# Recurrence gates as 64-channel blocks in four quarters of the TensorE array, with the queries placed between the last gates

**Profiler page.** The page is one execution under the profiler, slowest core; times in us unless marked ns, Lnnn a source line. Parts: engine busy times, 40 slices in busy tenths (PEclk is TensorE's granted clock), DMA queues, the critical chain, the costliest instruction groups (busy, mean ns, idle before and its releaser), DMA issues.

```text
span 604.3 us, 6409 instructions
## 1 busy us (share of the span) xinstructions
PE 554.6 (92%) x2358; PEld 298.7 (49%) x2358; DVE 298.7 (49%) x592; ACT 203.3 (34%) x372; POOL 103.3 (17%) x113
## 2 busy tenths in 40 slices
PE   0899999999999999999999999699999999999970
PEld 0445545554346665566545555464454454454430
DVE  0532646948303764021344455515765576666671
ACT  5422289972412201533411122210000543443440
POOL 3000000001501220000000000040232454453332
PEclk9999999999999999999999999769999999999995
DMA  7977664118537802600019511179999999999411
GB/s 278 387 239 205 207 203 145 36 35 285 183 124 187 283 1 73 193 0 1 1 26 390 211 69 70 70 241 398 398 364 361 349 331 358 348 324 337 165 49 47
DMA packets 74418, 120.44 MB, mean 199 GB/s; under 512 B 13890, under 2 KB 31635, under 8 KB 74387
## 3 DMA queue, kind: packets, MB, share of 16 engines
q1 hardware_dynamic: 63880, 104.23, 49.7%
q0 software_dynamic: 10368, 15.75, 7.3%
q10 hardware_dynamic: 138, 0.04, 0.0%
HBM read 115.51 MB, written 26.51 MB: 235 GB/s over the span
## 4 chain that ended last, share of the span: by engine, by line
PE 85%; ACT 4%; DVE 3%; issue 1%; DMA 1%; POOL 0%; POOLq 0%; DVEq 0%
PE ps L1104 25%; PE ms L1453 18%; PE ps L1386 12%; PE ps L1474 9%; PE ps L1179 6%; PE ps L1436 2%; PE ps L1124 2%; PE ps L1322 2%; PE ms L1124 1%; PE ps L1272 1%; PE ms L1357 1%; PE ps L1312 1%; PE ps L1291 1%; PE ms L1425 1%; DMA wring<-in_w_in_dram 1%
## 5 line engine op out<-in xcount | busy, mean ns | idle before, releaser
L1104 PE MATMUL ps<-r,wring 128*128 128x512 f32 (+1 forms) x512 | 143.7, 436 | 1.6 <-ACT mixT L897 0.9
L1104 PEld LDWEIGHTS ps<-r,wring 128*128 128x128 f32 x512 | 79.0, 191 | 67.3 <-issue 66.1
L1386 PE MATMUL ps<-wring,mixT 128*128 128x512 f32 x160 | 72.1, 599 | 0.5 <-DVE tmp L1865 0.5
L1453 PE MATMUL ms<-wring,tmp 128*128 128x512 f32 x128 | 57.7, 593 | 1.3 <-DVE tmp L2044 1.3
L684 POOL DMA_INDIRECT mixT<-h_rows,slot_tok x16 | 19.6, 1224 | 192.6 <-DVE slot_tok L1972 178.8
L1386 PEld LDWEIGHTS ps<-wring,mixT 128*128 128x128 f32 x160 | 29.2, 190 | 32.0 <-issue 31.3
L1453 PEld LDWEIGHTS ms<-wring,tmp 128*128 128x128 f32 x128 | 23.6, 190 | 27.9 <-issue 26.3
L1179 PE MATMUL ps<-wring,r 128*128 128x512 f32 x80 | 35.6, 598 | 0.5 <-issue 0.5
L1043 ACT ACTIVATE tmp<-ms 128x256 f32<-128x256 f32 x16 | 6.1, 384 | 88.6 <-PE ms L1453 88.6
L2079 DVE TENSOR_TENSOR tmp<-ps,tmp 128x512 f32<-128x512 f32 x32 | 22.1, 691 | 16.8 <-PE ps L1474 16.8
L1453 PE MATMUL ms<-r,tmp 128*128 128x512 f32 x64 | 30.1, 617 | 0.0
(11 more groups left out here) (318 smaller groups left out, 825.1 us busy)
## 6 DMA issues: line engine op xcount, KB each, us to landing
wring<-in_ada_w_dram SPq DMA_DIRECT2D x12, 2048.0 KB, 11.9
wring<-in_exp_w_dram SPq DMA_DIRECT2D x8, 2048.0 KB, 24.8
wring<-in_w_in_dram SPq DMA_DIRECT2D x16, 512.0 KB, 4.9
r<-in_exp_w_dram SPq DMA_DIRECT2D x4, 2048.0 KB, 22.5
wring<-in_exp_w_dram SPq DMA_DIRECT2D x8, 1024.0 KB, 18.8
tmp<-in_exp_w_dram SPq DMA_DIRECT2D x4, 2048.0 KB, 22.5
wring<-in_w_out_dram SPq DMA_DIRECT2D x2, 2048.0 KB, 12.3
vtok<-in_exp_w_dram SPq DMA_DIRECT2D x4, 1024.0 KB, 17.0
```

Of the source, the lines that this page charges most:

```text
L1104: i = mm(d, lhsT, r, start=first, stop=last)
L1386: i = mm(product(f"mx{t}")[:, half * 512:(half + 1) * 512], mixT[:, k, t * P:(t + 1) * P], w[:, k, :], start=(k == 0), stop=(k == KD - 1))
L1453: i = mm(ms[:, b, :], xgT[:, b, k, :], e13[u % 4][:, k, :], start=(k == 0), stop=(k == KD - 1))
```

**Timings so far.**

| what | before |
|---|---|
| median of 3 runs | 606.73 us (604.95 to 607.09) |
| profiled execution, its own time | 606.16 us |
| its span | 604.3 us |
| mean granted TensorE clock | 0.975 |
| TensorE matmul (PE) busy | 554.6 us (92%) |
| VectorE (DVE) busy | 298.7 us (49%) |
| ScalarE (ACT) busy | 203.3 us (34%) |
| GpSimd (POOL) busy | 103.3 us (17%) |
| chain that ended last | PE 85%; ACT 4%; DVE 3% |

**Reference program.**

```python
LRU_BLOCKS = 8
LRU_BS = LRU_W // LRU_BLOCKS            # 512 // 8 = 64
def rglru_scan(x, logit_r, logit_i, lam, h0, reverse):
    log_a = RGLRU_C * jax.nn.sigmoid(logit_r) * jax.nn.log_sigmoid(lam.astype(jnp.float32))
    a = jnp.exp(log_a)
    bterm = jnp.sqrt(-jnp.expm1(2.0 * log_a)) * jax.nn.sigmoid(logit_i) * x
...
    xb = xc.reshape(B, T, LRU_BLOCKS, LRU_BS)
    lr = jnp.einsum('btnc,sncd->sbtnd', xb, lru_wr.astype(f32)).reshape(2, B, T, LRU_W) \
        + lru_br.astype(f32)[:, None, None, :]
    li = jnp.einsum('btnc,sncd->sbtnd', xb, lru_wi.astype(f32)).reshape(2, B, T, LRU_W) \
        + lru_bi.astype(f32)[:, None, None, :]
```

**Modification.** Both gates of a tile and direction are made together, in two column parts (512, then 128). Each 128-channel product becomes two 64x64 matmuls per part. The first gate uses the two diagonal quarters of the array. The second uses the two others, so that its two halves land on each other's partitions; ScalarE puts them back with two Tanh instructions of 64 partitions each, in place of one of 128. Only the diagonal blocks of the weights are read, so the zeroing of `lruw` is dropped (a small memset stands in its place). The order of TensorE, of the ring and of ScalarE becomes k1, q0, gates of tile 2, q1, gates of tile 3, then ad6.

```diff
-        order += [(f"g{g}", "A") for g in range(4)] + turned(4, 5) + [("k1", "A")] + gates_order(2) + gates_order(3)
-        order += [("q0", "A"), ("q1", "A")] + adaln(6, 7)
+        order += [(f"g{g}", "A") for g in range(4)] + turned(4, 5) + [("k1", "A")]
+        order += [("q0", "A")] + gates_order(2) + [("q1", "A")] + gates_order(3) + adaln(6, 7)
...
-            nc.gpsimd.memset(lruw[:, :, :, :, :].rearrange("p w s c n -> p (w s c n)"), 0.0).then_inc(consts, 1)
+            nc.gpsimd.memset(zero[:, :], 0.0).then_inc(consts, 1)
...
-                        A(dst[:, 2 * (ch % 2) + s, :], ready(f"lr{ch}{s}{w}")[:, 0:N], ACT.Tanh, bias=hb[:, b:b + 1], scale=0.5) \
-                            .then_inc(took["A"], 1)
+                        src = ready(f"lr{ch}{s}{w}")[:, 0:N]
+                        if w == 0:
+                            A(dst[:, 2 * (ch % 2) + s, :], src, ACT.Tanh, bias=hb[:, b:b + 1], scale=0.5).then_inc(took["A"], 1)
+                            continue
+                        for h in range(2):
+                            rows_h, other = slice(h * LB, (h + 1) * LB), slice((1 - h) * LB, (2 - h) * LB)
+                            i = A(dst[rows_h, 2 * (ch % 2) + s, :], src[other, :], ACT.Tanh, bias=hb[rows_h, b:b + 1], scale=0.5)
+                        i.then_inc(took["A"], 1)
...
             take_k(1)
+            take_q(0)
             act.wait_ge(lru_done, 1)
             take_gates(2)
+            take_q(1)
             take_gates(3)
             decays(1)
             input_scales()
-            take_q(0)
-            take_q(1)
...
-                for w in range(2):
-                    wide(start(f"lr{ch}{s}{w}"), lruw[:, w, s, ch, :], xc[:, ch, :], True, True).then_inc(product_ready, 1)
+                dsts = [start(f"lr{ch}{s}{w}") for w in range(2)]
+                parts = (slice(0, NS), slice(NS, N))
+                for n, part in enumerate(parts):
+                    for w in range(2):
+                        for h in range(2):
+                            rows_h = slice(h * LB, (h + 1) * LB)
+                            o = (h if w == 0 else 1 - h) * LB
+                            i = mm(dsts[w][o:o + LB, part], lruw[rows_h, w, s, ch, rows_h], xc[rows_h, ch, part], start=True, stop=True)
+                        if n == len(parts) - 1:
+                            i.then_inc(product_ready, 1)
...
-            for ch in (2, 3):
-                gates(ch, 0)
-                gates(ch, 1)
-            wait_tile(pe, "qk", 0)
-            project("q0", weights("qk"), 0)
-            wait_tile(pe, "qk", 1)
-            project("q1", weights("qk"), P)
+            for n in range(2):
+                wait_tile(pe, "qk", n)
+                project(f"q{n}", weights("qk"), n * P)
+                gates(2 + n, 0)
+                gates(2 + n, 1)
```

**After the run.** The edit cost 2.5% of the run time.

The changed kernel takes 621.68 us (621.22 to 622.08) against 606.5 us before, a ratio of 1.0254 (95% interval 1.0233 to 1.0275): 15.2 us slower. The profiled execution took 621.22 us with a span of 619.5 us; TensorE's busy time fell from 554.6 to 551.6 us and ScalarE's rose from 203.3 to 209.7 us. The mean granted clock was 0.968 in the profiled execution and 0.962 in the three others, which took 621.59 to 622.08 us; what is read from the trace holds for the one execution.

The account below looks back on a forecast made before the run. TensorE was taken to bound the stretch from 57 to 186 us. Little of the 8.2 us saved on gates is kept, and stalls around v1 move all behind by 9 us: 606.7 + 9 = 615.7 us, range 610.0 to 619.5.

Parts of the forecast that it names:

- the main mechanism: Tiles 2 and 3: the new order moves VectorE's second recurrence by 17 us, ad8 waits, and all behind moves by 9 us.
- quarters overlap on TensorE: Gates on TensorE: a pair falls from 2.2 to about 1.15 us, 8.2 us less TensorE work, little of it kept.
- ScalarE then paces the gates: Gates: ScalarE's takes of a pair grow to 2.4 us and, with three ring buffers, pace them; gd stays near 85 us.
- VectorE's late take of aT6 holds ad8: Before ad8: VectorE takes aT6 near 165.5 us, so ad8 waits until about 165.7; TensorE stalls 8 us after v1.
- the granted clock: Behind the TensorE stall: a fall of the granted clock would add to the forecast time; no size was given.
- the rival that quarter matmuls are slow by themselves: Rival stated for the spare-matmul run: pairs of gates stay at 2.4 us, time at 612 to 615 us; no chance given.

**Why the prediction had the direction right and the size wrong.**

The forecast was 615.7 us (610.0 to 619.5), that is 9 us slower; measured were 621.68 us, 15.2 us slower. The direction and the main mechanism held, and the size missed the range by 2.2 us.

**The main cause is the order.** With the query projections q0 and q1 between the last gates, ScalarE can't finish the gates of tile 3 before q1 is through, so VectorE's second recurrence starts at 151.4 us instead of 129.9, and TensorE waits for in-order takes behind it. The order alone, with the old gates, cost 9.2 us (616.24 against 607.0). The quarters and the split takes alone, in the old order, cost 6.0 us (613.0 against 607.0). That the two give the 15.2 us of the whole doesn't split it cleanly: the 6.0 us hold up to 3.3 us of three pairs of gates at half clock (2.41 instead of 1.31 us each) and 2.0 us of q0 and q1 (19.44 instead of 17.47), and with the change the same pairs took 1.31 us and q0 and q1 ran at full clock. Nor do the 9.2 us confirm the 9 us of the forecast: they hold 1.6 us of half clock in two modulation products (5.20 instead of 3.57), which the forecast left out, and none of its quarters. That the figures meet is luck.

The dropped zeroing of `lruw` plays no visible part: in four other runs without it the first gates started at 62.5 to 63.4 us, and in the kernel before at 63.1. Why they start only at 64.1 us in the trace of the change stays open.

**That quarters overlap on TensorE: right.** A pair of gates, 2.18 us by the old price of 1.09 for each, took 1.25 to 1.31 us (forecast 1.15). Sixteen gates fell from about 17.4 to 10.2 us (eight pairs). The Trainium skill ("TensorEngine Tiling (Array Packing)", section PSUM Bottleneck) says that tiling speeds up TensorE but not the emptying of PSUM. This case agrees: a take of one gate stayed at 0.79 us, and the second gate's take doubled.

**That ScalarE then paces the gates: right, but a consequence was misread.** The forecast left gd, the product behind the gates of tiles 0 and 1, near 85 us, since ScalarE's row shifts gate it. Those shifts stand behind the very takes that grew: the last ended at 86.7 us, and gd came at 86.8 us after 2.60 us of idle time. In the old order, with the second gate taken by one Tanh (which leaves its halves exchanged), gd came at 84.7 us, and the kernel took 3.0 us less than with two.

**That VectorE's late take of aT6 holds ad8: right, and not all.** The modulation product ad8 needs the buffer that VectorE frees by taking aT6, after the second recurrence. ad8 waited 7.94 us (forecast 8) at 169.9 us (forecast 165.7; 3.3 us of the difference was already there when q0 ended). I named this as the only channel. With aT6 and aT7 taken in the middle of the recurrence, the kernel gained only 1.7 us (619.97), because the value product v2 then waited 4.8 us for ScalarE's take of v1, queued behind exponentials that need the differences after the recurrence. With both takes moved forward it took 613.27 us, 8.4 less than the change, and little more than with the old order put back (ratios to before 1.0115 and 1.0097): with the quarters in, these two waits carry nearly all that the order costs. Parallel waits with one late source hide each other; removing one doesn't price it.

**The step that failed is the term left out of the sum: the granted clock.** The forecast said that a fall of the clock "would add to it" and gave it 0 us. In the trace after, the half clock made gd take 3.64 instead of 2.40 us and ad8 with ad9 5.24 instead of 3.57, and g and k0 together lost 0.4: 3.3 us. Taken off the measured time, an estimate, that leaves 618.4 us, inside the range. Without it the lateness at v2, 14.9 us, would be 11.6. Of that 0.9 us came from the first 57 us of this one trace, 0.7 from gd, whose wait grew by more than the gates before it saved, and the other 10.0 from the stalls at the gates and the wait for ad8, where I had 9. In the old order the clock was even dearer: with the quarters the clock fell to half in the gates and a pair took 2.41 us, more than the 2.18 us of two full-array gates. Ten spare matmuls in the idle gaps kept it full and took the kernel from 613.0 to 608.11 us, from a ratio of 1.0097 to one of 1.0028. So the rival that quarter matmuls are slow by themselves is out: the same pairs took 1.31 us between spare matmuls. The Trainium skill ("TensorE: Matmul & The Clock Gate", Part 1) says that the throttled state, 1.2 GHz, is the default and activity releases it to 2.4. The rows agree: the clock went to 0.50 when TensorE turned its saved time into waiting, and stayed at 1.00 when it was kept busy.

**What remains open.** The trace of the change is one execution; the three others had a lower mean clock (0.962 against 0.968) and took 0.4 to 0.9 us longer, so their share of the clock may differ from the 3.3 us, which is read from its rows; no run kept the clock full in the new order. Whether it is the idle time that lowers the clock or also the light load of the quarter matmuls around it wasn't separated: the spare matmuls changed both. The costs overlap: one Tanh gave back 3.0 us and the kept clock 4.2 to 4.9, together more than the 6.0 to explain, and the two weren't run together. Whether quarters in the old order, one take per gate and a kept clock would be faster than before wasn't tried. The remaining 1.8 us of the kept-busy run may be q0's later start, at 122.5 instead of 120.1 us behind ScalarE's takes; this wasn't isolated.

**What to carry to other kernels.**

Before you shorten work on the busiest engine, ask which engine takes its results: if that one paces the stage, the saved time turns into idle time, and idle time can cost the clock of the work around it (here 4.2 to 4.9 us, given back by spare matmuls). When you move work in one in-order list, follow every list that it delays to each take that frees a shared buffer, and count all waits that a late producer can cause, not only the first. Price a clock fall for each new gap of the matmul engine from a stretch of the same trace that has one.

**What the runs showed of the hardware.**

- Four 64x64 quarters worked at once on fp32: four products of 512 and four of 128 columns in 1.25 to 1.31 us, against 2.18 us for the two full-array products of 640 columns that they replace.
- A Tanh of 64 partitions by 640 took 789 ns and one of 128 partitions 794 ns, and the one of 64 may read one half of the partitions and write the other half.
- The clock fell behind some short gaps and not behind others. An idle time of 2.6 us before gd (after matmuls of 32 columns of the array) was followed by half clock, 0.97 and 1.64 us were not. With quarters in the old order the last three pairs of gates of tiles 2 and 3, behind waits of 2.9 and twice 0.96 us, ran at half clock. The dense q0 began at 125.97 us there, and the clock was 0.52 from 126 to 130 us and 1.00 after; with one Tanh per gate q0 began at 123.3 us, and the clock was already 0.98 from 124 to 128 us.
- The same gap doesn't always do it: behind the gates of tile 2, with a wait of 2.31 us each time, q1 took 8.89 us with the change and 10.58 and 10.49 us in the two runs with takes moved forward, whose work up to there is the same.
